# Relative attention biases laid out by the host, and a denser interleave of small vector sums

## The edit

The host lays out the biases as the 128 x 4 x 384 tile that attention reads, and one 768 KB load brings it, issued by GpSimd right after its gate weights. The table's load, the one-hot load, the four matmuls, the four evictions, the four stores to scratch, the skewed load and the waits on them are gone. The small sums are advanced four steps ahead of each piece and not two; the generator has 28 steps.

```diff
@@ tensor_program
-        def rel_matmul(h):
-            b = 4 + h
-            P.wait_ge(*s_c["rel"])
-            P.wait_ge(*s_oh["onehot"])
-            bank_free(b)
-            e.matmul(bk[b][:, :], c_rel[0:32, h:h + 1].to_broadcast([32, 128]), OH[0:32, :], start=True,
-                     stop=True).then_inc(*pe_s.mark(("rel", h)))
-            reader[b] = [(act_s, ("rel", h))]
...
-            if 1 <= i <= 4:
-                rel_matmul(i - 1)
@@ vector_program
         def small_sums():
-            V.wait_ge(*s_c["rel"])
+            V.wait_ge(*s_c["fb"])
...
         for i in range(8):
             if i >= 1:
-                next(sums, None)
-                next(sums, None)
+                for _ in range(4):
+                    next(sums, None)
             split(i)
             if i % 2:
                 conv(i)
...
         for h in range(4):
-            V.wait_ge(*s_b["skew"])
+            V.wait_ge(*s_b["relative"])
@@ scalar_program
-        e.dma_start(c_rel[0:32, :], I["rel"]).then_inc(*s_c.mark("rel", 16))
-
-        e.dma_start(OH[0:32, :], I["onehot"]).then_inc(*s_oh.mark("onehot", 16))
...
-        def rel_out(h):
-            A.wait_ge(*pe_s["rel", h])
-            e.activation(REL[:, h, :], bk[4 + h][:, :], ACT.Copy).then_inc(*act_s.mark(("rel", h)))
-
...
-            if 1 <= i <= 4:
-                rel_out(i - 1)
...
             A.wait_ge(*dve_s["ty", 7])
-            for h in range(4):
-                A.wait_ge(*s_r[h]["rel"])
@@ gpsimd_program
         e.dma_start(RGf, I["rg"]).then_inc(*s_rg.mark("rg", 16))
-        for h in range(4):
-            G.wait_ge(*act_s["rel", h])
-            e.dma_start(scr[h].rearrange("(p n) -> p n", p=128), REL[:, h, :]).then_inc(*s_r[h].mark("rel", 16))
-        for h in range(4):
-            G.wait_ge(*s_r[h]["rel"])
-        skew = bass.AP(scr.tensor, 127, [[511, 128], [65536, 4], [1, 384]])
-        e.dma_start(BT, skew).then_inc(*s_b.mark("skew", 16))
+        e.dma_start(BT, I["rel"]).then_inc(*s_b.mark("relative", 16))
@@ the host's side
+def relative(rel_bias):
+
+    at = np.array([[bucket(p + 128 - j) for j in range(384)] for p in range(128)])
+    return np.asarray(rel_bias)[at].transpose(0, 2, 1)
...
-    arrays["rel"] = I["rel_bias"]
+    arrays["rel"] = relative(I["rel_bias"])
```

More of the change, by code:

```diff
@@ L341, in build @@
     s_id, s_m, s_c = sig("d_ident"), sig("d_mask"), sig("d_small")
-    s_oh, s_wf, s_rg, s_b, s_l = sig("d_onehot"), sig("d_wf"), sig("d_rg"), sig("d_skew"), sig("d_sel")
-    s_r = [sig(f"d_rel{h}") for h in range(4)]
+    s_wf, s_rg, s_b, s_l = sig("d_wf"), sig("d_rg"), sig("d_relative"), sig("d_sel")
     s_fg, s_rt, s_io, s_nf, s_o = sig("d_final"), sig("d_router"), sig("d_iota"), sig("d_normf"), sig("d_out")
@@ L367, in build @@
     bk = [nc.alloc_psum_tensor(f"bank{i}", [128, 512], F32) for i in range(8)]
-    scr = nc.dram_tensor("scratch", [4, 128 * 512], F32, kind="Internal").ap()
     class Two:
@@ L396, in build @@
     c_fb = sm[:, 480:481]
-    c_rel = sm[:, 484:488]
     c_es = sm[:, 488:500]
@@ L417, in build @@
     DL, DR = mat("dl", 124, 4), mat("dr", 140, 4)
-    OH = row("oh", 198, 512)
-    REL = mat("rel", 190, 4, 512)
     WF, FZ = row("wf", 200, 256).rearrange("p (k n) -> p k n", k=8), row("fz", 87, 256)
@@ L2340, in sync_program @@
         S.wait_ge(*s_o[1, 1])
-        for h in range(4):
-            S.wait_ge(*s_r[h]["rel"])
     programs = (sync_program, scalar_program, vector_program, gpsimd_program, tensor_program)
@@ L2398, in constants @@
             bias[4 + i, :, at:at + 128] = alibi(x, np.abs(x) <= 128, SLOPES_W[h])
-    onehot = np.zeros((32, 512), np.float32)
-    for u in range(512):
-        onehot[bucket(255 - u), u] = 1.0
     iota = np.tile(np.arange(1, 33, dtype=np.float32), (128, 1))
     tri = np.triu(np.ones((128, 128), np.float32))
-    return dict(ident=np.eye(128, dtype=np.float32), cmask=cmask, onehot=onehot, iota=iota, tri=tri), bias
+    return dict(ident=np.eye(128, dtype=np.float32), cmask=cmask, iota=iota, tri=tri), bias
 def cols(w, c0, n):
```

## What the kernel has to compute

```python
def t5_bucket(dist):
    n = jnp.maximum(dist, 0)
    nf = jnp.maximum(n, 1).astype(jnp.float32)
    large = MAX_EXACT + (jnp.log(nf / MAX_EXACT) / math.log(MAX_DISTANCE / MAX_EXACT)
                         * (N_BUCKETS - MAX_EXACT)).astype(jnp.int32)
    large = jnp.minimum(large, N_BUCKETS - 1)
    return jnp.where(n < MAX_EXACT, n, large)
...
        bias = jnp.moveaxis(rel_table[t5_bucket(dist)], -1, 0)
        sc = jnp.einsum('bqhcd,bkhcd->bchqk', qb, k).astype(jnp.float32) * scale + bias.astype(jnp.float32)
        sc = jnp.where(dist >= 0, sc, -jnp.inf)
```

## Baseline

| | |
|---|---|
| time, median of three | 1839.05 us |
| profiled execution, its own time | 1840.45 us |
| its span | 1838.6 us |
| TensorE busy | 1550.3 us (84%) |
| VectorE busy | 759.9 us (41%) |
| ScalarE busy | 599.3 us (33%) |
| chain that ended last | PE 61%, DMA 32%, DVE 3%, ACT 1% |

### Its profile

How to read it: one execution, slowest core, us unless ns; L and a number is a source line. 1 busy time by engine, 2 the same in 40 slices (tenths; PEclk the granted TensorE clock), 3 DMA queues, 4 the chain that set the end, 5 groups by cost and what they waited for, 6 DMA issues and landing times.

```text
span 1838.6 us, 34073 instructions
## 1 busy us (share of the span) xinstructions
PE 1550.3 (84%) x15318; PEld 1186.8 (65%) x15318; DVE 759.9 (41%) x1531; ACT 599.3 (33%) x1065; POOL 77.5 (4%) x89
## 2 busy tenths in 40 slices
PE   8999999999999999976666666899999966666665
PEld 7989998999899998542323332799896533232232
DVE  6796668887465666110101110546664100110111
ACT  5765646665455654000000000546642000000001
POOL 2020001000020101000000000001010000000000
PEclk9999999999999999998888888899999978888878
DMA  7443446555473558999999999843488999999997
GB/s 286 162 162 138 148 185 233 188 183 199 160 275 118 204 230 358 389 428 430 429 430 430 430 430 429 366 174 143 185 351 341 427 430 430 430 430 430 431 430 307
DMA packets 46144, 568.02 MB, mean 309 GB/s; under 512 B 6768, under 2 KB 7312, under 8 KB 10800
## 3 DMA queue, kind: packets, MB, share of 16 engines
q1 hardware_dynamic: 40176, 552.62, 73.5%
q0 software_dynamic: 3952, 12.55, 1.9%
q10 hardware_dynamic: 1872, 0.69, 0.1%
HBM read 563.73 MB, written 2.10 MB: 308 GB/s over the span
## 4 chain that ended last, share of the span: by engine, by line
PE 61%; DMA 32%; DVE 3%; another core or an unknown queue 2%; ACT 1%; SPq 1%; issue 0%; DVEq 0%; ACTq 0%
DMA slab<-in_slabs 32%; PE bank L574 14%; PE bank L575 13%; PE bank L576 13%; PE bank L1091 6%; PE bank L1134 3%; PE bank L1150 1%; PE bank L544 1%; PE bank L917 1%; PE bank L976 1%; DVE wl L1172 1%; PE bank L940 1%; PE bank L1068 1%; SPq L2335 1%; DVE xc L1289 0%
## 5 line engine op out<-in xcount | busy, mean ns | idle before, releaser
L1091 PE MATMUL bank<-slab,xe 128*32 128x256 f32 x4096 | 309.8, 458 | 155.7 <-DMA slab<-in_slabs 154.3
L1172 DVE TENSOR_TENSOR wl<-slab,wh 128x1024 fp32r<-128x1024 f32 (+1 forms) x286 | 348.1, 1230 | 193.6 <-ACT wh L1806 193.3
L574 PE MATMUL bank<-hth,wh 128*128 128x256 f32 x1344 | 387.5, 288 | 0.1
L575 PE MATMUL bank<-htl,wh 128*128 128x256 f32 x1344 | 380.0, 283 | 0.0
L576 PE MATMUL bank<-hth,wl 128*128 128x256 f32 x1344 | 379.9, 283 | 0.0
L1806 ACT ACTIVATE wh<-slab 128x1024 fp32r<-128x1024 f32 (+1 forms) x286 | 296.3, 1045 | 161.1 <-PE bank L576 158.2
L1091 PEld LDWEIGHTS bank<-slab,xe 128*32 128x32 f32 x4096 | 142.9, 127 | 304.2 <-DMA slab<-in_slabs 194.2
L574 PEld LDWEIGHTS bank<-hth,wh 128*128 128x128 f32 x1344 | 257.2, 191 | 12.8 <-issue 10.1
L575 PEld LDWEIGHTS bank<-htl,wh 128*128 128x128 f32 x1344 | 257.5, 192 | 0.1
L576 PEld LDWEIGHTS bank<-hth,wl 128*128 128x128 f32 x1344 | 257.3, 191 | 0.0
L1134 PE MATMUL bank<-slab,ha 128*32 128x256 f32 x2048 | 144.5, 431 | 77.9 <-DMA slab<-in_slabs 76.5
(11 more groups left out here) (380 smaller groups left out, 2192.2 us busy)
## 6 DMA issues: line engine op xcount, KB each, us to landing
slab<-in_slabs SPq DMA_DIRECT2D x251, 2048.0 KB, 47.9
slab<-in_slabs SPq DMA_DIRECT2D x23, 1024.0 KB, 11.0
bias<-in_bias POOLq DMA_DIRECT2D x32, 192.0 KB, 3.1
bias<-in_bias POOLq DMA_DIRECT2D x8, 256.0 KB, 5.5
x<-in_x SPq DMA_DIRECT2D x2, 512.0 KB, 4.4
rg<-in_rg POOLq DMA_DIRECT2D x1, 1024.0 KB, 8.9
scratch<-rel POOLq DMA_DIRECT2D x4, 256.0 KB, 6.4
bt<-scratch POOLq DMA_DIRECT2D x1, 768.0 KB, 4.9
```

The source lines that it names most:

```text
L574: e.matmul(o, wh, xh, start=start, stop=False, skip_group_check=True)
L575: e.matmul(o, wh, xl, start=False, stop=False, skip_group_check=True)
L1091: t = e.matmul(bk[bank][32 * j:32 * j + 32, 0:256], XE[:, c, :], w[:, k, 256 * j:256 * j + 256], start=(c == 0), stop=(c == 7))
L1172: e.tensor_tensor(lo, src, hi.bitcast(F32), ALU.subtract).then_inc(*dve_l.mark(p))
```

## On the chip

About level: a run takes 0.24% less time than it did.

The changed kernel takes 1833.53 us, the median of 19 runs (1832.32 to 1837.73); the kernel before took 1838.35 us beside it (19 runs, 1836.28 to 1839.41). The medians differ by 4.8 us. The ratio is 0.9976, with a 95% interval from 0.997 to 0.9982, which is 3.3 to 5.5 us.

The account below looks back on a forecast made before the run. The prediction took TensorE to bound the kernel from 20 to some 200 us; 4.6 us for four bias matmuls plus 0.3 us of idle time gave 4.9 us, so 1834.1 us, range 1832.2 to 1836.6 us.

Parts of the forecast that it names:

- The way to slower: From 900 to 1300 us, mean granted clock 0.88 falls by 0.02, costing some 7 us, giving 1841 us; slower 0.04.
- two terms: On TensorE: four bias matmuls taken out, 4.6 us; idle time ahead of gates 4 and 5 removed, 0.3 us.

## Afterwards

### Why the prediction was right

The main cause: four bias matmuls left TensorE's stream, 4.96 us between the first piece and the first gates, and the sums put four at a time kept that gain. With the four matmuls alone put back the kernel took 1839.02 us (ratio 1.0004, interval 0.9995 to 1.0012); with the sums alone put back to two at a time it took 1838.6 us (1.0, 0.9991 to 1.0009). With lambda's exponential where it stood, ahead of the tanh, each part is needed, and alone each brings nothing that the runs can tell; in the traces each alone is worth some 0.5 us. Together they take 0.9976 of the time of before.

In what follows a piece is 128x1024 of weights, and piece 0 the first of them. The gates are pairs of small products behind the eight pieces of the first projection; each goes into one of four banks, which ScalarE empties with tanh. Two starts of TensorE are compared counted from its piece 0, as that moved between executions.

Point by point, what was predicted and what came:

- TensorE bounds the kernel from 20 to some 200 us, so what leaves its stream comes off the end. Right: the lead that TensorE had at the last gates, 4.82 us at 57 us, was 4.9 us at 738 us, when the first expert began, and the medians differ by 4.8 us. The stretch is longer than was said: TensorE was busy 509.4 of 512 us from 73 to 585 us. Behind 738 us it waits for slabs (busy 301 of 435 us, DMA share 1.00), and the lead of 6.0 us of the kernel with the exponential moved was still there at 1176 us, 6.3 us.
- Each bias matmul holds 1.14 us, the four 4.6 us. A little low. Counted from the first piece, the first gates start after 28.08 us before and 23.12 us after: 4.96 us, 1.24 us each. The term took the gap between the two neighbours, 1.26 us, less one ordinary step of 0.12 us; it missed that the first matmul behind a bias matmul is slower too: it took 0.39 us and not 0.28, and the one behind it started 0.22 us later and not 0.12.
- Alone the bias part brings almost nothing, as gates 4 and 5 wait for a bank that ScalarE empties only behind lambda's exponential. Right in size, with one thing unforeseen. With the sums back at two at a time TensorE idled 3.15 us there, and counted from piece 0 gates 4 and 5 started 2.14 us earlier than before. But behind that idle time the granted clock was 0.58 of full, and the step to the next gates took 6.33 us and not 4.68 as before, so that 0.49 us were left there. With the sums still two at a time and only the exponential moved behind the first four pairs of tanh the kernel took 1833.89 us (0.9976, 0.9967 to 0.9984), so the wait ran through ScalarE's order.
- Four sums a step put the exponential at about 45 us, the bank is wanted at about 47.3 us, and the 0.33 us that TensorE idled before the change comes on top. Right but for the size. It ran at 44.81 us, and gates 4 and 5 started at 47.83 us without a wait. Counted from the first piece the lead grew by 0.49 us there and by 0.08 us more at the next gates, 0.57 us in all; with the sums alone four at a time it grew by the same (0.49 and 0.57 us). The bracket of a timeline row counts idle time from the modelled end of the last matmul, later than the moment at which the next could have started, and so tells less than the wait costs.
- VectorE's last convolution ends near 51 us, gates 6 and 7 are wanted near 52 us. Right: it ended at 50.67 us (47.73 + 2.94), and they started at 52.43 us.
- VectorE, busy 19.86 of 20 us from 80 to 100 us, may give back up to 1.5 us. It gave back nothing: it was busy 19.90 us there after the change, TensorE had no idle time, and the lead stayed at 4.8 to 4.9 us. VectorE could start this stretch earlier because it had waits to give up ahead of it: from 20 to 80 us they fell from 13.4 to 7.4 us.
- The 768 KB load among the first slabs delays no piece. Right: issued at 10.6 us, it took 10.3 us to land, and its tile is first used at 123.5 us. The third slab's first high part even started earlier, 14.07 us behind piece 0 and not 17.05. With the four matmuls alone put back it stayed at 13.98 us, so the matmuls by themselves did not hold it. With the bias part as before and only the sums four at a time it was 15.82 us, right behind the eviction of a bias that ScalarE runs ahead of it; before the change it came at the end of a wait for the slab, and what kept that slab isn't shown.
- The way to slower, a lower granted clock among the experts, did not come: over all runs the median of the mean clock was 0.929 before and after. In the two profiled executions it was 0.88 before and 0.87 after from 900 to 1300 us.

The sum by the traces is 4.96 + 0.57 = 5.5 us from piece 0. In the two profiled executions piece 0 itself started 0.71 us later after the change, which I take for spread, as six kernels had it between 14.30 and 15.88 us; how much of it is in the medians isn't shown, and 5.5 us is the upper end of the interval of the measured gain (3.3 to 5.5 us). So two terms were some tenths low, 0.6 us together, and that the predicted total of 4.9 us came within 0.1 us of the medians' 4.8 us is partly luck; the mechanism is shown, the last half microsecond of its size isn't.

### What to carry to other kernels

When work leaves the bounding engine, look at the next wait that it will reach early, and move what stands in front of that before counting the gain. Here an exponential of 0.2 us, ahead of the tanh in ScalarE's program order and behind 14 small sums that VectorE ran after its last convolution, would otherwise have held back nearly the whole gain. Moving the one instruction behind the first evictions did as much as running the sums earlier (1833.89 us and 1833.53 us).

### What the runs showed of the hardware

- With the bias part of the change alone, a wait that the profile gives as 3.15 us cost TensorE 5.0 us: 3.3 us from the moment at which the next matmul was due (48.08 + 0.12 us) to its start at 51.51 us, and 1.7 us behind it, where the granted clock was 0.58 of full for 2.7 us and 0.84 for 3.6 us more, and the step between two groups of gates took 6.33 us and not 4.60. A saving that ends in an idle gap can thus be lost beyond the gap. Behind the short wait of the kernel before, 0.33 us by the profile, the granted clock stayed at 1.00 and that step took 4.68 us.
- TensorE's first matmuls run slow at the start of the program while the windows show a granted clock of 1.00: 11 matmuls in 2 us up to 12 us in both kernels, then 20 in one and 13 in the other, about half of the later rate while it lasts. Piece 0 began between 14.30 and 15.88 us in the six profiled executions, apart by 1.6 us, more than the 0.5 us that the wait at gates 4 and 5 was worth. Whether the code has a part in it stays open.
